# Where the mLSTM gates are made in a hybrid mLSTM / HGRN2 layer, and the order of work in the mLSTM scan

### What does this kernel compute?

```python
xm, zm, om, fh, qh, ih, zh = split(rmsnorm(x, g_norm) @ w_in)
xc = silu(causal_conv(xm))                      # needed by the gates
q, k, v = xc @ w_q, xc @ w_k, xm @ w_v          # per head
gates = concat(q, k, v) @ w_gate + b_gate       # 8 numbers per token
ig, lf = gates[..., :4], log_sigmoid(gates[..., 4:])
# mLSTM by chunks, stabilised by a running maximum m:
b = cumsum(lf); logD = b_t - b_s + ig_s; m_t = max(max_s logD, b + m_prev)
s = (q k^T) * exp(logD - m_t);  g = exp(b + m_prev - m_t)
h = (s v + g q C) / max(|s 1 + g q n|, exp(-m_t))
C, n = decay * C + (w k)^T v, decay * n + w k
hm = layernorm(h) * sigmoid(om);  hm = (hm + m_skip * xc) * silu(zm)
# HGRN2: S_t = diag(f_t) S_{t-1} + k_t v_t^T, o_t = S_t^T q_t; rmsnorm(o) * silu(zh)
y = rmsnorm(x + concat(hm, oh) @ w_out)
```

### What was edited?

The gate sums, the scans and the maxima of the gates are made by unit within the last HGRN head and right behind it. The gate arrays lie in the buffers A1, A3 and AC of HGRN, which that head has used up. Chunk maxima come from a reduction and a scan over 8 numbers instead of a scan over all tokens. z and o of the first unit and the transposes of the gates stand ahead of the barrier. In the mLSTM stage GpSimd's roots and h of the first pass come at d = 1, the second gating and the mix at d = 6, the sample scores of a head one slot later, and z and o have four buffers in both passes.

```diff
+        IG, SPt, GN = A1[0:4, :], A3[0:4, :], AC[0:4, :]
+        T1, T3 = IG, GN
...
+        LAST = [[["x0"], ["x1"], ["c0"], ["c1"], ["g0"], ["g1"], [], []],
+                [["x0", "x1"], ["x2"], ["c0"], ["c1", "c2"], ["g0"], ["g1"], ["g2"], []]]
...
-            return slice((k % (3 if p == 0 else 4)) * 2 * n, ((k % (3 if p == 0 else 4)) + 1) * 2 * n), n
+            return slice((k % 4) * 2 * n, (k % 4 + 1) * 2 * n), n
... TensorE, mlstm(p)
-                zo(p, 0, 1, "o")
                 for u in range(nu):
                     qk(p, 0, u)
-                gate_tokens(p)
...
-                        if i == 0:
+                        if i == 1:
                             s_scores(h)
-                        if i == 1:
+                        if i == 2:
                             s_av(h)
                             s_norm(h)
... TensorE, end of hgrn(p)
-                ringD.use([0, 1, 2])
-                for u in range(nu):
-                    if p == 1 and u == 1:
-                        hs_update(7, 2)
-                        hs_update(7, 3)
-                    if u == 2:
-                        tr_o(p, 7, 0)
-                        tr_o(p, 7, 1)
-                    gate_sums(p, u)
-                for u in range(2 if p == 1 else 0, nu):
-                    tr_o(p, 7, u)
-                stage_arrive(e, END["hgrn%d" % p])
+                if p == 1:
+                    hs_update(7, 2)
+                    hs_update(7, 3)
+                ringD.use([0, 1, 2, 3, 6])
                 for c, w in ((0, "z"), (0, "o"), (1, "z")):
                     zo(p, 0, c, w)
+                for u in range(nu):
+                    tr_o(p, 7, u)
+                zo(p, 0, 1, "o")
+                gate_tokens(p)
+                stage_arrive(e, END["hgrn%d" % p])
... ScalarE: gate_in by unit in slots 5, 6 (and 7) of the last head, gate_out at the end of hgrn(p)
+            def gate_in(p, u):
...
+                e.activation(out=IG[:, c0:c0 + n], in_=banks[b][0:4, 0:n], func=AF.Identity, bias=bg[:, 0:1])
+                e.activation(out=SPt[:, c0:c0 + n], in_=banks[b][32:36, 0:n], func=AF.Exp, scale=-1.0, bias=bgf[32:36, 1:2]
+                             ).then_inc(*a_gate.up(p, "SP", u))
+                e.wait_ge(*a_gate.at(p, "SP", u))
+                e.activation(out=SPt[:, c0:c0 + n], in_=SPt[:, c0:c0 + n], func=AF.Ln, bias=one4[0:4, 0:1]).then_inc(*a_gate.up(p, "ln", u))
... VectorE: gates(p) of one piece becomes gate_scan, gate_max (by unit), gate_ends, gate_sub, gate_decay
+                m = e.tensor_reduce(out=Mx[:, t0:t1], in_=IG[:, t0 * 128:t1 * 128].rearrange("p (c t) -> p c t", t=128), axis=AX.X, op=ALU.max)
...
+                e.tensor_tensor_scan(out=Rall[:, 0:8], data0=Mx[:], data1=Mx[:], initial=minit[:, 0:1], op0=ALU.max, op1=ALU.max)
... VectorE, mlstm(p)
-                    for want, step in ((1, divisors), (5, gating2), (4, gating)):
+                    for want, step in ((1, divisors), (6 - p, gating2), (4, gating)):
... VectorE, end of hgrn(p)
                 update(p, 7, 7)
+                gate_max(p, 1)
                 if p == 1:
-                    for q4 in range(2):
-                        hs_add(7, q4)
+                    mix(1, 6, 2)
+                    hs_add(7, 0)
+                    hs_add(7, 1)
+                    gate_scan(1, 2)
                 squares(p, 7, nu - 1)
                 if p == 1:
-                    for q4 in range(2, 4):
-                        hs_add(7, q4)
-                for u in range(nu):
+                    gate_max(1, 2)
+                gate_ends(p)
+                gate_sub(p, T1, "T1")
+                if p == 1:
+                    hs_add(7, 2)
+                    hs_add(7, 3)
+                mix(p, 7, 0)
+                gate_sub(p, T3, "T3")
+                gate_decay(p)
+                for u in range(1, nu):
                     mix(p, 7, u)
... GpSimd, mlstm(p)
-                        if d == 2:
+                        if d == 1 + p:
                             roots(p, hh, u)
                             hidden(p, hh, u)
...
-                        if d == 5:
+                        if d == 6 - p:
                             m_mix(p, hh, u)
```

More of the change, by code:

```diff
@@ L154, in build_program @@
         bg, ginit, minit = four[:, 0:2], four[:, 2:3], four[:, 3:4]
+        Mx = sb("Mx", [4, 8], F32)
+        Rall, Rprev, DARG = (sb(n, [4, 24], F32) for n in ("Rall", "Rprev", "DARG"))
+        Dblk = sb("Dblk", [4, 4, 24], F32)
+        mo = sb("mo", [4, 17], F32)
         mhalf = sb("mhalf", [128, 1], F32)
@@ L185, in build_program @@
             with ExitStack() as sg:
-                mskg, IG, SPt, GN, AG, MT, T1 = (sb(n, [4, 1152], F32, sg) for n in ("mskg", "IG", "SPt", "GN", "AG", "MT", "T1"))
-                bigm = sb("bigm", [4, 128], F32, sg)
+                sb("low", [128, 8192], F32, sg)
             woA = sb("woA", [128, 16, 512], BF16, s2)
@@ L205, in build_program @@
                 Kp = [sb("Kp%d" % i, [128, 4, 128], BF16, sm) for i in range(2)]
-                zb = sb("zb", [128, 3072], BF16, sm)
-                ob = sb("ob", [128, 3072], BF16, sm)
+                zb = sb("zb", [128, 4096], BF16, sm)
+                ob = sb("ob", [128, 4096], BF16, sm)
                 with ExitStack() as sg:
[L209 to L214, removed]
                     xtok = sb("xtok", [51, 1024], F32, sg)
@@ L286, in build_program @@
         v_pad, p_sct = sig("v_pad"), sig("p_sct")
-        g_gate, p_gate, a_gate, v_gate = (sig(n) for n in ("g_gate", "p_gate", "a_gate", "v_gate"))
+        p_gate, a_gate, v_gate = (sig(n) for n in ("p_gate", "a_gate", "v_gate"))
         g_head, p_proj, a_proj, v_proj = (sig(n) for n in ("g_head", "p_proj", "a_proj", "v_proj"))
@@ L338, in build_program @@
                 [["f0", "f1"], ["f2"], ["x0", "x1"], ["x2"], ["q0", "q1"], ["c0", "q2"], ["c1", "z0"], ["z1", "z2", "c2"]]]
+        LAST = [[["x0"], ["x1"], ["c0"], ["c1"], ["g0"], ["g1"], [], []],
+                [["x0", "x1"], ["x2"], ["c0"], ["c1", "c2"], ["g0"], ["g1"], ["g2"], []]]
         def fillers(p, h, s):
-            return [(w[0], int(w[1])) for w in FILL[p][s] if h < 7 or w[0] in "xc"]
+            return [(w[0], int(w[1])) for w in (FILL if h < 7 else LAST)[p][s]]
         wseq = [("f", 0), ("q", 0)] + [("v", c) for c in range(8)] + [("z", 0)]
@@ L407, in post_steps @@
                 d = A - (8 * h + min(units(p)[u][3], 8) - 1)
-                if 0 < d < 6:
+                if 0 < d < 7:
                     out.append((h, u, d))
@@ L463, in gate_sums @@
                 c0, n, _, _ = units(p)[u]
-                b = hbank(ringG, ("gif", p, u), a_gate, p, "SP", u)
+                b = hbank(ringD, ("gif", p, u), a_gate, p, "SP", u)
                 w = min(n, 1024 - c0)
@@ L849, in hgrn @@
                                 conv(p, h, u)
+                            elif kind == "g":
+                                gate_sums(p, u)
                             else:
@@ L855, in hgrn @@
                         output(p, h, s)
-                        if h > 0 and 4 <= s < 4 + nu:
-                            tr_o(p, h - 1, s - 4)
+                        if h > 0 and 4 <= s - h // 7 < 4 + nu:
+                            tr_o(p, h - 1, s - h // 7 - 4)
                     if p == 0 and h == 0:
@@ L927, in conv_rows @@
                                  ).then_inc(*a_gate.up("xtok", hf))
[L929 to L939, removed]
+            def gate_in(p, u):
+                c0, n, _, _ = units(p)[u]
+                b = ringD.of("gif", p, u)
+                if u == 0:
+                    last = len(units(p)) - 1
+                    e.wait_ge(*v_chain.at(p, 7, "KM", last))
+                    e.wait_ge(*v_chain.at(p, 7, "QM", last))
+                    e.wait_ge(*g_chain.at(p, 7, "EpR"))
+                e.wait_ge(*p_gate.at(p, "IF", u))
+                e.activation(out=IG[:, c0:c0 + n], in_=banks[b][0:4, 0:n], func=AF.Identity, bias=bg[:, 0:1])
[3 more added lines that the diff above has]
+                e.activation(out=SPt[:, c0:c0 + n], in_=SPt[:, c0:c0 + n], func=AF.Ln, bias=one4[0:4, 0:1]).then_inc(*a_gate.up(p, "ln", u))
             def gate_out(p):
@@ L982, in zo @@
                 e.wait_ge(*p_zo.at(p, k, c, w))
-                kb = k - (3 if p == 0 else 4)
+                kb = k - 4
                 if kb >= 0:
@@ L1189, in hs_state, with last_head @@
                 e.activation(func=AF.Copy, out=Sb16[:, 8 * hf:8 * hf + 8, :], in_=Sst[hf][:]).then_inc(*a_hs.up(h, "Sb", hf))
+            def last_head(p, s):
+                if s == 1 and p == 1:
+                    kmt(p, 7, 1)
+                elif s == 2 and p == 0:
+                    kmt(p, 7, 1)
+                elif s == 3:
+                    conv_silu(p, 7, 0)
+                elif s == 4:
+                    if p == 1:
+                        kmt(p, 7, 2)
+                    for u in range(1, len(units(p))):
```

(140 more changed lines are left out.)

5 lines of the change are left out of this document (1 added, 4 removed).

### Where does the old version spend its time?

The page is one execution under the profiler, slowest core; times in us unless marked ns, Lnnn a source line. Parts: engine busy times, 40 slices in busy tenths (PEclk is TensorE's granted clock), DMA queues, the critical chain, the costliest instruction groups (busy, mean ns, idle before and its releaser), DMA issues.

```text
span 1011.5 us, 21921 instructions; the slowest of 8 cores (1002.3 to 1011.5 us)
## 1 busy us (share of the span) xinstructions
PE 862.4 (85%) x5312; PEld 478.3 (47%) x5358; DVE 622.4 (62%) x1422; ACT 512.4 (51%) x982; POOL 442.7 (44%) x636
## 2 busy tenths in 40 slices
PE   3789999998769788769998889989885699888996
PEld 2336554554445343335445556655543455554443
DVE  4325577776367565448525778777745378888435
ACT  3444456656256453136446666667634464554042
POOL 5032344444303544511033666676641357777500
PEclk9899899999989998999999999999998699998899
DMA  9384133222126652464335444445441755633844
GB/s 223 51 161 72 23 55 51 43 43 43 22 30 96 100 90 42 126 190 171 127 64 84 106 109 108 105 113 129 108 126 33 144 149 152 173 126 111 191 148 167
DMA packets 78803, 106.32 MB, mean 105 GB/s; under 512 B 4731, under 2 KB 63739, under 8 KB 78558
## 3 DMA queue, kind: packets, MB, share of 16 engines
q0 software_dynamic: 16960, 39.85, 25.0%
q1 hardware_dynamic: 61726, 65.08, 20.5%
HBM read 117.78 MB, written 26.98 MB: 143 GB/s over the span
## 4 chain that ended last, share of the span: by engine, by line
PE 57%; DVE 12%; issue 12%; ACT 7%; DMA 5%; POOL 5%; DVEq 1%; ACTq 0%; POOLq 0%; SPq 0%
PE bank L690 23%; PE bank L671 11%; PE bank L736 4%; PE bank L787 2%; DVE s_KM L1666 2%; DMA s_xtH<-x 2%; PE bank L473 1%; ACT s_Sb L1189 1%; PE bank L722 1%; POOL s_hn L2108 1%; PE bank L515 1%; POOL s_XA L2120 1%; PE bank L545 1%; DVE s_st L1479 1%; PE bank L586 1%
## 5 line engine op out<-in xcount | busy, mean ns | idle before, releaser
L690 PE MATMUL bank<-s_xnT,s_wr 128*128 128x384 bf16 (+1 forms) x1889 | 398.1, 359 | 29.9 <-ACT s_QS L1080 11.6
L690 PEld LDWEIGHTS bank<-s_xnT,s_wr 128*128 128x128 bf16 x1920 | 181.9, 100 | 184.8 <-issue 56.8
L1695 DVE SCALAR_TENSOR_TENSOR s_SG<-s_SG,s_Rt,bank 128x128 f32<-128x128 f32 x128 | 43.8, 342 | 103.3 <-PE bank L768 79.0
L1992 POOL TENSOR_TENSOR s_SQ<-s_Oh 128x384 bf16<-128x384 f32 (+1 forms) x40 | 39.5, 987 | 95.9 <-ACT s_Oh L1163 71.8
L1973 POOL TENSOR_TENSOR s_QMf<-s_A,s_Rt 128x256 f32<-128x256 f32 x64 | 38.8, 636 | 95.0 <-ACT s_Rt L1111 95.0
L2120 POOL TENSOR_TENSOR s_XA<-s_t1t,s_zb 128x384 bf16<-128x384 f32 (+1 forms) x40 | 39.6, 1009 | 69.0 <-DVE s_t1t L1524 69.0
L1935 POOL DMA_DIRECT2D s_wr<-w_seq x60 | 35.4, 590 | 67.1 <-PE bank L690 56.0
L1640 DVE TENSOR_TENSOR_SCAN s_AC<-s_msk,s_A 128x384 f32<-128x384 bf16 (+1 forms) x40 | 45.2, 1149 | 30.1 <-ACT s_A L1098 30.1
L1297 ACT ACTIVATE s_junk<-s_Y 128x512 bf16<-128x512 f32 x34 | 21.4, 630 | 75.4 <-POOLq L315 46.9
L736 PE MATMUL bank<-s_wr,s_xnT 128*128 128x512 bf16 x272 | 59.0, 379 | 0.0
L1666 DVE SCALAR_TENSOR_TENSOR s_KM<-s_A,s_AC 128x384 bf16<-128x384 f32 (+1 forms) x40 | 43.7, 1118 | 21.9 <-ACT s_AC L1118 21.9
(11 more groups left out here) (273 smaller groups left out, 1900.9 us busy)
## 6 DMA issues: line engine op xcount, KB each, us to landing
s_wr<-w_seq POOLq DMA_DIRECT2D x60, 512.0 KB, 6.9
s_Y<-x SPq DMA_DIRECT2D x17, 512.0 KB, 7.3
y<-s_Y SPq DMA_DIRECT2D x17, 512.0 KB, 2.7
s_Sst<-sS SPq DMA_DIRECT2D x16, 512.0 KB, 6.0
sSo<-s_Sst SPq DMA_DIRECT2D x16, 512.0 KB, 4.1
s_Cst<-sC SPq DMA_DIRECT2D x16, 512.0 KB, 4.4
sCo<-s_Cst SPq DMA_DIRECT2D x16, 512.0 KB, 3.0
s_xtO<-x SPq DMA_DIRECT2D x9, 512.0 KB, 4.7
```

What stands on the lines that cost most here:

```text
L690: m = e.matmul(banks[b][:, 0:n], lhsT=wr[:, slot, k, :], rhs=xnT[:, k, c0:c0 + n], start=k == 0, stop=k == 7)
L1695: e.scalar_tensor_tensor(out=SG[:, h, :], in0=SG[:, h, :], scalar=Rt[h % 2][:, i:i + 1], in1=banks[ringU.of("u", p, h, i)][:, 0:128], op0= ...
```

### How fast was the old version?

| | |
|---|---|
| median of 3 runs | 1015.06 us (1015.0 to 1019.75) |
| profiled execution, slowest core | 1013.06 us |
| span of the profiled core (core 4) | 1011.5 us |
| TensorE matmul busy | 862.4 us, 85% |
| VectorE busy | 622.4 us, 62% |
| ScalarE busy | 512.4 us, 51% |
| GpSimd busy | 442.7 us, 44% |
| TensorE busy in the 40 slices, in tenths | 3789999998769788769998889989885699888996 |
| granted clock in the 40 slices, in tenths | 9899899999989998999999999999998699998899 |

### What happened to the run time?

Change in run time: -2.4%.

The kernel takes 989.46 us (median of 4 executions, 987.38 to 990.25) against 1015.03 us before: the ratio is 0.9756, with a 95% interval of 0.9724 to 0.9787. The profiled execution took 989.98 us, with a span of 988.2 us on its slowest core, core 6. In some executions the cores of one half of the chip run some per cent longer at a lower granted clock; the times of kernels here are medians of the executions without it.

The account below looks back on a forecast made before the run. Last HGRN head and switch to mLSTM were held latency-bound, TensorE waiting for a serial gate chain. Gates 8 us (first pass) and 15 (second), first scan 6, sample scores 1: 30 us less, 985 us, range 971 to 1001.

Parts of the forecast that it names:

- first pass's gates: Last HGRN head to first token projection, first pass: sums in the head's slots, about 20 us in place of 28.3, 8 us less.
- second pass's gates: First gate sum to the scan, second pass: 34 us in place of 48.9, 15 us less, with state load and memset still serial.
- first mLSTM scan: First pass's scan: TensorE's transposes wait 10.0 us for GpSimd's h; earlier roots and h remove most, 6 us less.
- sample scores: mLSTM stage: moving them one slot on gives about 1 us.
- Roots and h one slot earlier: GpSimd in the first mLSTM scan: removes most of the 10.0 us wait for h, 6 us less.
- only permits the later mix: Fourth z/o buffer in the mLSTM stage: enables the later mix, with no gain of its own in the sum.
- The way to the other side: Both last heads' slots 3 us longer, 48 us in all, barrier overlap and scans' gain lost: about 1030 us; slower 0.03.

### Why was the prediction right in its sum and wrong in its terms?

The prediction was 985 us with a range of 971 to 1001. Measured were 989.46 us, 25.6 us less than before, where 30 were forecast. The sum was made of four terms (first pass's gates, second pass's gates, first mLSTM scan, sample scores). Two of them missed widely, and in opposite directions. Stretches below are medians of the eight cores, one profiled execution of each kernel:

- **Main cause of the result: the first mLSTM scan.** The prediction gave it 6 us, from the 10.0 us that TensorE's transposes waited for GpSimd's h. It gained 23.4 us (116.4 to 93.0 us, median of the cores). With only GpSimd's roots and h put ahead of the mix, and nothing else of the change, the kernel took 996.32 us against 1015.0 (ratio 0.9825, 0.9787 to 0.9862), and the scan 95.6 us. The wait named was the right one, and the term was mis-sized. The wait's own 10.0 us is what TensorE showed as idle for h. But the transposes stand ahead of the tile's own product, so each late h also delayed the state, the mask and the next tile: TensorE idled 17.3 us in the scan of before and 2.8 us after. And the clock had come down behind such gaps: for 13.3 us of its work TensorE stood at the lower of its two levels, which costs an estimated 6.7 us, and after the change not at all (granted clock 1.00 in place of 0.94). TensorE's busy time fell by more, from 100.73 to 91.25 us; the remaining 2.8 us stay open. A forecast from the clock row of that stretch would have had the clock's part.
- **It is the order, not the slot.** "Roots and h one slot earlier" was how the prediction put it. With the roots at their old slot but the mix moved behind them, the scan took 92.1 us. The roots had stood behind a mix that itself waited for VectorE, and started 3.9 to 5.7 us after their input was ready, unit after unit; afterwards 0.2 us. The Trainium skill says of this in "PSUM — Partial Sum Buffer", section "Engine vs sequencer instructions", that the queues of ScalarE, VectorE and GpSimd are strict FIFO; this trace agrees, with roots that start at 346.55 us for an input that was there at 340.81.
- **The fourth buffer for the gating inputs z and o "only permits the later mix".** That held: without it, the late mix kept ScalarE waiting 16.7 us and the scan took 100.8 us, 7.8 us more.
- **The first pass's gates.** 8 us less were forecast, 10.0 us came. With the new gates alone, and the mLSTM stage as before, the kernel took 1006.3 us (ratio 0.991, 0.988 to 0.9941), and its first scan 116.0 us: the gates do not make the scan faster.
- **The second pass's gates: the step that failed.** The prediction had 34 us in place of 48.9 from the first gate sum to the scan, "15 us less". From the start of the last head to the second slot of the scan the kernel took 77.5 us against 73.7: 3.8 us more. The prediction took for granted that TensorE projects z and o while the gate chain runs, and that the state load lasts 5.35 us as before. Neither held. First, the projections waited 9.0 us for banks that VectorE frees only behind its gate work, and the last part of the gate chain waited for a mix behind those projections. With VectorE's order changed so that the state products are added first, the wait was 2.7 us and the stretch from the last HGRN slot to the scan's first slot 37.3 us in place of 44.6. Second, before the change the state load was issued 0.5 us ahead of GpSimd's load of 2 MB of output weights; after it, 2.9 to 5.0 us behind. Both loads wait for the gates' decays. Before, these came last, and SyncE had long issued its stores of the convolution rows. Now they are ready ahead of the barrier: the weight load goes out right behind it, while SyncE, whose order is unchanged, first waits 3.1 us for the convolution rows and issues four stores. The state load then took 12.20 us. With the weight load moved behind it, it took 5.53 us, and the stretch from the last HGRN slot to the second slot of the scan 47.9 us in place of 54.7. The two repairs give 7.3 and 6.8 us of the 18.8 that are missing, and the last head's slots grew by 4.0 us; no run had both repairs. The Trainium skill, in "DMA: Bandwidth & Descriptors", section "Issuing engines are not separate DMA queues", says that DMAs from different engines end on the same 16 DMA engines and interleave; the trace agrees, since the state load from SyncE more than doubled in time beside the weight load from GpSimd.
- **The sample scores one slot on** were to give 1 us. They gave nothing that would be seen: two kernels whose second passes differ in this alone both take 141.3 us from the first to the last slot of the second scan, with 138 to 148 us on single cores.
- **The way to the other side** was that each slot of the two last heads grows by 3 us, to about 1030 us in all. From the first to the last of the eight slots the kernel took 19.8 us for 18.7 in the first pass and 23.1 for 19.1 in the second: 5 us in all, and not 48. The sum of this way was wrong as well: 1015 and 48 less 30 is 1033, and 1040 with the scans' 7 us lost.

So the total came out near the forecast by luck: the first scan gave 17.4 us more than its term and the first pass's gates 2.0 more, the second pass's gates 18.8 less, and 2.8 us went between the passes. What stays open is where these 2.8 us go. They come with the faster scan: with only the roots and h ahead of the mix, the stretch between the passes was 314.7 us, where it was 311.6 before and 314.4 after the whole change.

### What carries over to other kernels?

In a queue that runs in order, look at what an engine does while the input of its next piece is ready. A piece that waits and that nobody needs soon (here the mix, which held ready roots back by 3.9 to 5.7 us in each unit) is worth moving behind the piece that TensorE waits for, even if TensorE's own wait row shows only 10 us. Where the granted clock of a stretch is below 1.00 and gaps are being closed, count the clock as well: here about 7 of 24 us. When work is moved ahead of a barrier, ask again for each buffer and bank who frees it and in which order, and which transfers were issued first: a gate chain and a state load that were hidden or alone before met new neighbours here and used up all that the move was to give in the second pass.

### What did the runs show of the hardware that was not expected?

- The clock's part of a stall. In the first scan of the kernel before, TensorE was at the lower level of its clock for 13.7 us in three stretches (mean granted clock 0.94), with gaps of 2.1 us at most in what its transposes waited for h. One change of another engine's order (GpSimd's roots and h ahead of the mix) brought the clock back to 1.00, and TensorE's busy time from 100.73 to 89.71 us; an estimated 6.7 us of that is the clock's part, half of the 13.3 us of work at the lower level.
- A load of 512 KB of states took 4.0 to 5.9 us on the eight cores, from its issue to the first use of the data, when issued 0.5 us ahead of a load of 2 MB from GpSimd, and 9.6 to 12.5 us when issued 2.9 to 5.0 us behind it.
